# Five projection tiles of a head in five PSUM banks, and the last sum of squares in another bank

### What is the reference?

```python
def prep(hh):
    q, v, zf, zb, g = jnp.split(hh @ w_in, 5, axis=-1)
    q = jax.nn.silu(q.astype(F32))

    def forget(z):
        f = lb + (1.0 - lb) * jax.nn.sigmoid(z.astype(F32))
        return _heads(jnp.log(f)), _heads(1.0 - f)
    return _heads(q), _heads(v.astype(F32)), forget(zf), forget(zb), g
...
def step(S, inp):                      # chunks of 64, run forwards and backwards
    qc, kc, gc, vc = inp
    b = jnp.cumsum(gc, axis=2)
    ...
    o = (jnp.einsum('bhts,bhsv->bhtv', scores, vc)
         + jnp.einsum('bhtk,bhkv->bhtv', qc * jnp.exp(b), S))
...
def readout(o, g):
    o = _rms(o.transpose(0, 2, 1, 3), norm_g.reshape(H, V)).reshape(B, T, H * V)
    o = o * jax.nn.silu(g.astype(F32))
    return o.astype(w_out.dtype) @ w_out
```

### Which lines change?

For heads 2 to 15 the first five tiles go to banks 1, 6, 7, 2 and 0, and each waits for what last used its bank: the second inverse root's Ln for bank 1, the first two readouts for banks 6 and 7, the V units for bank 2, and the last Ln for bank 0. The sixth tile goes to bank 1 and waits for the first eviction; from the seventh on the tiles are as before. In all heads but the last the last sum of squares goes to bank 0 instead of bank 6, and waits for the third Ln instead of the first readout. The scores, V units and the modulation product, which use banks 6, 7 and 2 next, wait for the evictions of the tiles there. The arithmetic is the same.

```diff
--- before.py
+++ after.py
@@ -708,6 +708,8 @@
         def pe_wm(e, h):
             e.wait_ge(ld_wm, 16 * (h + 1))
             e.wait_ge(v_v, sum(len(v_units(t)) for t in range(-1, h)) + 2)
+            if h > 0:
+                e.wait_ge(a_ev, 20 * (h + 1) + 4)
             for kc in range(8):
                 mm = e.matmul(pb[2][0:2, :], lhsT=sc2b_t[:, kc::8], rhs=wmod[:, kc, :], start=(kc == 0), stop=(kc == 7))
             mm.then_inc(p_wm, 1)
@@ -720,17 +722,31 @@
                 return []
             return [(g, u) for u in (range(5) if s % 2 == 0 else range(5, 9))]
 
+        def pj_bank(h, t):
+            return pb[(1, 6, 7, 2, 0)[t]] if h >= 2 and t < 5 else pb[t % 2]
+
         def pe_proj(e, h, bi, i):
             k = (h * 5 + bi) * 4 + i
             s0, sz = TBS[bi]
             if bi == 0 and i == 0:
                 e.wait_ge(ld_wq, 16 * (h + 1))
-            if k >= 2:
-                e.wait_ge(a_ev, k - 1)
-            if h >= 2 and bi == 0 and i < 2:
-                e.wait_ge(a_rl, 5 * (h - 2) + 3 - i)
+            t = 4 * bi + i
+            if h < 2 or t >= 6:
+                if k >= 2:
+                    e.wait_ge(a_ev, k - 1)
+            elif t == 0:
+                e.wait_ge(a_ev, 20 * h)
+                e.wait_ge(a_rl, 5 * (h - 2) + 2)
+            elif t < 3:
+                e.wait_ge(v_ro, 5 * (h - 2) + t)
+            elif t == 3:
+                e.wait_ge(v_v, sum(len(v_units(r)) for r in range(-1, h - 1)))
+            elif t == 4:
+                e.wait_ge(a_rl, 5 * (h - 1))
+            else:
+                e.wait_ge(a_ev, 20 * h + 1)
             for kc in range(8):
-                mm = e.matmul(pb[k % 2][:, 0:sz], lhsT=wq[:, kc, i * 128:(i + 1) * 128], rhs=hT0[:, kc, s0:s0 + sz],
+                mm = e.matmul(pj_bank(h, t)[:, 0:sz], lhsT=wq[:, kc, i * 128:(i + 1) * 128], rhs=hT0[:, kc, s0:s0 + sz],
                               start=(kc == 0), stop=(kc == 7))
             mm.then_inc(p_pj, 1)
 
@@ -745,6 +761,9 @@
                 e.wait_ge(v_v, k if k >= 9 else k - 3)
             if wm > 0:
                 e.wait_ge(v_wm, wm)
+            if u == 0 and g > 0 or u == 5:
+                if g > 1 or u == 5 and k > 9:
+                    e.wait_ge(a_ev, 20 * (2 * g - 1 + (u == 5)) + 4)
             if 0 < k < 9:
                 e.wait_ge(n_ev, 18)
             for cc in range(2):
@@ -796,8 +815,8 @@
             if q < 2:
                 if h > 0:
                     e.wait_ge(v_ro, 5 * (h - 1) + 1 + q)
-                    if q == 0:
-                        e.wait_ge(a_rl, 5 * h)
+                if 0 < h < NH - 1:
+                    e.wait_ge(a_ev, 20 * (h + 1) + 2 + q)
             else:
                 e.wait_ge(v_P, 9 * h + q - 1)
             Q, K = QQ[h % 2], KK[h % 2]
@@ -849,8 +868,10 @@
                     mm = e.matmul(oc, lhsT=Sbf[di][:, n, :], rhs=Q[:, di, cs], start=False, stop=(di == ds[-1]))
             mm.then_inc(p_o, 1)
 
-        def ss_bank(b):
-            return pb[3][:, 256:512] if b == 3 else pb[(0, 1, 0, 3, 6)[b]]
+        def ss_bank(h, b):
+            if b == 3:
+                return pb[3][:, 256:512]
+            return pb[(0, 1, 0, 3, 0 if h < NH - 1 else 6)[b]]
 
         def pe_ss(e, h, b):
             k = 5 * h + b
@@ -865,8 +886,11 @@
             elif b == 2:
                 e.wait_ge(a_rl, 5 * h + 1)
             elif b == 4:
-                e.wait_ge(v_ro, 5 * h + 1)
-            e.matmul(ss_bank(b)[:, 0:sz], lhsT=ones_bf[:], rhs=osq[k % 2][:, 0:sz], start=True, stop=True).then_inc(p_ss, 1)
+                if h < NH - 1:
+                    e.wait_ge(a_rl, 5 * h + 3)
+                else:
+                    e.wait_ge(v_ro, 5 * h + 1)
+            e.matmul(ss_bank(h, b)[:, 0:sz], lhsT=ones_bf[:], rhs=osq[k % 2][:, 0:sz], start=True, stop=True).then_inc(p_ss, 1)
 
         def pe_heads(e):
             for s in range(-1, NH):
@@ -1129,7 +1153,7 @@
             c0, nc_ = s0 // 128 - TU[u][0], sz // 128
             s4 = su[u].rearrange("p (g c j) -> p g c j", g=4, j=64)
             k = (h * 5 + bi) * 4 + i
-            src = pb[k % 2][:, 0:sz]
+            src = pj_bank(h, 4 * bi + i)[:, 0:sz]
             e.wait_ge(p_pj, k + 1)
             if i == 0:
                 if h > 0:
@@ -1207,7 +1231,7 @@
             elif b >= 2:
                 e.wait_ge(g_S, 34 * h + 34)
                 e.wait_ge(v_T, 34 * h + 34)
-            e.activation(out=r, in_=ss_bank(b)[:, 0:sz], func=AF.Ln, bias=EPS, scale=1.0 / 128).then_inc(a_rl, 1)
+            e.activation(out=r, in_=ss_bank(h, b)[:, 0:sz], func=AF.Ln, bias=EPS, scale=1.0 / 128).then_inc(a_rl, 1)
             e.wait_ge(a_rl, k + 1)
             e.activation(out=r, in_=r, func=AF.Exp, scale=-0.5).then_inc(a_rt, 1)
 
```

### What does the profiler show before the change?

The page is one execution under the profiler, slowest core; times in us unless marked ns, Lnnn a source line. Parts: engine busy times, 40 slices in busy tenths (PEclk is TensorE's granted clock), DMA queues, the critical chain, the costliest instruction groups (busy, mean ns, idle before and its releaser), DMA issues.

```text
span 2014.3 us, 34777 instructions; the slowest of 8 cores (2003.3 to 2014.3 us)
## 1 busy us (share of the span) xinstructions
PE 1639.1 (81%) x10464; PEld 864.4 (43%) x10464; DVE 1511.2 (75%) x1957; ACT 1367.5 (68%) x1715; POOL 396.1 (20%) x746
## 2 busy tenths in 40 slices
PE   2789888898889878898887799877777786876787
PEld 0355555555555455554554544432232232322333
DVE  2765777776776768776777677559989999997887
ACT  2765766666676667767677233378999999998722
POOL 1002122221122122221222300002422324223000
PEclk9699999999999999999998799888889898888889
DMA  9311342223412333123323855222232322315337
GB/s 198 108 32 30 58 71 43 40 49 60 70 28 45 56 55 58 34 29 60 50 40 90 189 178 202 68 32 32 33 41 32 45 29 32 53 17 162 89 105 214
DMA packets 128782, 143.85 MB, mean 71 GB/s; under 512 B 100292, under 2 KB 100420, under 8 KB 124758
## 3 DMA queue, kind: packets, MB, share of 16 engines
q0 software_dynamic: 44224, 54.53, 18.7%
q1 hardware_dynamic: 81304, 78.69, 13.9%
q10 hardware_dynamic: 3072, 8.39, 1.3%
HBM read 164.20 MB, written 40.30 MB: 102 GB/s over the span
## 4 chain that ended last, share of the span: by engine, by line
PE 45%; ACT 20%; issue 17%; DVE 14%; POOLq 2%; POOL 1%; DVEq 1%; ACTq 0%; DMA 0%; SPq 0%
PE ps L733 19%; PE ps L629 6%; PE ps L671 5%; PE ps L936 4%; PE ps L972 3%; ACT arena L1300 3%; PE ps L995 3%; ACT arena L1169 2%; ACT L1137 2%; DVE arena L1589 2%; POOLq L467 2%; DVE arena L1758 2%; ACT arena L1175 1%; DVE arena L1598 1%; DVE arena L1514 1%
## 5 line engine op out<-in xcount | busy, mean ns | idle before, releaser
L733 PE MATMUL ps<-arena 128*128 128x512 bf16 (+1 forms) x2560 | 560.8, 372 | 54.5 <-ACT arena L1137 49.6
L733 PEld LDWEIGHTS ps<-arena 128*128 128x128 bf16 x2560 | 245.8, 101 | 314.3 <-issue 110.5
L512 POOL TENSOR_SCALAR arena<-arena,small 128x128 bf16<-128x128 f32 x544 | 190.7, 372 | 544.5 <-DVE arena L1514 302.4
L995 PE MATMUL ps<-arena 128*128 128x512 bf16 (+1 forms) x640 | 176.7, 396 | 55.0 <-ACT arena L1300 50.5
L936 PE MATMUL ps<-arena 128*128 128x512 bf16 (+1 forms) x640 | 152.6, 405 | 59.8 <-DVE arena L1685 56.9
L1146 ACT ACTIVATE arena<-ps 128x512 f32<-128x512 f32 (+1 forms) x160 | 86.4, 551 | 165.1 <-PE ps L733 163.3
L1300 ACT ACTIVATE arena<-ps,rgvh 128x512 f32<-128x512 f32 (+1 forms) x320 | 180.0, 655 | 11.4 <-PE ps L995 7.8
L1514 DVE SCALAR_TENSOR_TENSOR arena<-arena,small,ps 128x128 f32<-128x128 f32 x512 | 144.4, 341 | 38.6 <-PE ps L785 35.3
L1530 DVE TENSOR_TENSOR arena<-ps,mask 128x512 bf16<-128x512 f32 x144 | 93.0, 682 | 94.0 <-PE ps L812 93.7
L753 PE MATMUL ps<-arena 128*128 128x256 bf16 x1152 | 140.6, 277 | 15.2 <-DVE arena L1522 15.2
L972 PE MATMUL ps<-arena 128*128 128x512 bf16 x512 | 125.2, 402 | 31.0 <-ACT arena L1315 31.0
(11 more groups left out here) (176 smaller groups left out, 3215.1 us busy)
## 6 DMA issues: line engine op xcount, KB each, us to landing
arena<-hgw POOLq DMA_DIRECT2D x16, 1024.0 KB, 8.9
arena<-adaw POOLq DMA_DIRECT2D x12, 1024.0 KB, 10.4
arena<-x SPq DMA_DIRECT2D x4, 2048.0 KB, 35.7
arena<-rgw POOLq DMA_DIRECT2D x32, 256.0 KB, 6.9
arena<-x SPq DMA_DIRECT2D x16, 512.0 KB, 5.2
x<-arena SPq DMA_DIRECT2D x16, 512.0 KB, 3.0
arena<-x SPq DMA_DIRECT2D x64, 128.0 KB, 4.2
out<-arena ACTq DMA_DIRECT2D x64, 128.0 KB, 2.8
```

The lines of the kernel that those rows point to most:

```text
L512: e.tensor_scalar(out=Sbf[di][:, n, :], in0=Tst[di][(j - 1) % 4], scalar1=RV[d][:, n:n + 1], scalar2=1.0, op0=ALU.mult, op1=ALU.mult).then ...
L733: mm = e.matmul(pb[k % 2][:, 0:sz], lhsT=wq[:, kc, i * 128:(i + 1) * 128], rhs=hT0[:, kc, s0:s0 + sz], start=(kc == 0), stop=(kc == 7))
L995: mm = e.matmul(PU[u % 3][:, 0:sz], lhsT=axb[hh % 2][:, (axi * 2 + d) * 2 + ic, ao * 128:(ao + 1) * 128], rhs=xcb[hh % 2][:, ic, s0:s0 + s ...
```

### How fast was the old version?

| | before |
|---|---|
| time, median of 3 runs | 2016.94 us (2015.63 to 2018.35) |
| the profiled execution | 2015.84 us, its slowest core's span 2014.3 us |
| granted TensorE clock, mean of the eight cores | 0.918 to 0.921 of full |
| TensorE (PE) busy | 1639.1 us, 81% of the span |
| VectorE (DVE) busy | 1511.2 us, 75% |
| ScalarE (ACT) busy | 1367.5 us, 68% |
| GpSimd (POOL) busy | 396.1 us, 20% |
| projection matmuls, L733 | 560.8 us, 2560 of them, first at 80.3 us, last at 1091.7 us |

### What was expected?

The prediction took TensorE's waits at head borders, for ScalarE's first eviction and VectorE's first readout, as the bound: 8 x 5.0 + 6 x 1.2 = 47 us, cut to 41 for new waits, giving 1976 us, range 1962 to 1998.

### Faster or slower?

Change in run time: -2.5%.

| | before | after |
|---|---|---|
| time, median | 2017.64 us of 4 runs | 1965.90 us of 4 runs (1962.65 to 1972.21) |
| ratio after to before | | 0.9751, 95% interval 0.9719 to 0.9782 |
| the profiled execution | 2015.84 us | 1972.21 us |
| spans of the eight cores, mean | 2008.4 us | 1958.5 us |
| granted TensorE clock, mean by core | 0.918 to 0.921 | 0.922 to 0.926 |

The kernel became about 50 us faster (2.5%).

A forecast was written before the change was run, and what follows sets the result against it.

The forecast's parts named there:

- the first eviction: At head borders TensorE's third projection tile waits for ScalarE to empty a bank, 49.6 us in all; removed at 14 borders.
- The second wait: At borders without a last V unit the last sum of squares waits for VectorE's first readout, 22.8 us; would go.
- The border without a last V unit: Earlier last sum, no 2.17 us pause, probably no slow restart: six tiles end 5.0 us sooner, at eight borders.
- The new wait that the prediction named: At the border, keys and readouts on VectorE may not be ready for the earlier transposes; no separate size.
- The border with a last V unit: TensorE is itself late there, so only its pause of 1.17 us goes; counted as 1.2 us at six borders.
- The count of the borders: Of 14 changed borders, eight lack a last V unit and six have one: 8 x 5.0 + 6 x 1.2 = 47 us.
- The 6 us taken off for new waits: Part of the 47 us returns as new waits at the busy border, so 41 us off is likeliest.
- the second slow restart: After the border's pause four tiles took 8.75 us, 7.07 at the other border; the slowness probably goes with the pause.
- The sum of squares: At borders without a last V unit the last sum could start when the last square ends, near 659.9 instead of 661.1.

### Why was the prediction right, and where it was off?

The main cause of the measured outcome is that, at the border between two heads, TensorE works on five projection tiles of the next head while ScalarE is still at the last head's exponentials, inverse roots, rates and table load. Before, it had banks for two and stood still until ScalarE evicted the first; four tiles then stood between that eviction and the transposes, the next work of the head. The stretch from ScalarE's rates (its last small exponential) to the first transpose fell from 10.01 to 6.36 us, mean of the borders before heads 2 to 15, while the two other stretches of a head changed by 0.18 and 0.04 us. With these tiles alone, and the last sum of squares left as it was, the kernel took 1974.71 us, a ratio of 0.9779; the whole change gave 1965.90 us and 0.9751.

**What bounds the kernel there.** The prediction said that TensorE waits at the head borders for the first eviction and, at half of them, with the last sum of squares for a readout on VectorE, and that both waits would go. The first did: on the slowest core TensorE waited 49.6 us for that eviction before and 19.0 us after. Only 31.5 of the 49.6 us, which the prediction put at the borders, stood at the fourteen that the change touches; most of what is left stands elsewhere. The second wait, 22.8 us, went in name, but the sums of squares now wait 37.4 us for their squares where they had waited 20.8 us: the time in front of the last sum fell only from 2.93 to 1.98 us a border. The prediction did not count the total: it took 1.2 us a border, up to the end of the square, and 0.95 us could be had.

**The border without a last V unit, forecast at 5.0 us.** (A V unit is a piece of the product V; at every other border one stands right ahead of the last sum of squares.) At the border that the forecast was read from, the stretch from the sum of squares to the sixth tile shrank by 5.7 us (16.6 to 10.9). As a mean of such borders the stretch from rates to transposes gave 4.2 us (9.77 to 5.54). The 5.0 us were read from a costly example: before the change the four tiles behind the first eviction were slow there, 8.75 us, and the border took 10.86 us, as 20 of the 56 of this kind did on the eight cores; at the other 36 they ran at full clock and it took 9.17 us. The new wait that the prediction named, for keys and readouts on VectorE, came only at 20 of 56 borders and is 0.18 us as a mean.

**The border with a last V unit, forecast at 1.2 us: this term was mis-sized.** It gave 3.1 us (10.24 to 7.17). The forecast took only the pause of 1.17 us from one border, and there the four tiles behind the pause ran at full clock, 7.07 us. That was the cheap minority of its kind: 21 of 56 borders, with pauses of 0.9 to 1.4 us. At the other 35 the pause was 2.8 to 4.4 us and the tiles were slow, 8.75 us.

**The count of the borders, eight and six: wrong.** The border before head h is the tail of step h - 2, so heads 2 to 15 have seven of each kind; the tail of step 14, which has no V units, comes before no head. With the right count and the forecast sizes the sum is 7 x 5.0 + 7 x 1.2 = 43 us; with the measured sizes it is 7 x 4.2 + 7 x 3.1 = 51 us. The wrong count had added 4 us, and so it hid by luck a part of what the second term lacked.

**The 6 us taken off for new waits.** They came as 0.18 us a head ahead of the rates (2.5 us in all) and as 0.18 us in front of the transposes at one kind of border (1.3 us), some 4 us together. The second kind of border gave more than they took. So 1976 us was 10 us too slow, inside its range of 1962 to 1998.

**The clock.** The prediction held that the second slow restart would probably go with the pause. At the one border without a last V unit that it was read from, the granted clock was 0.84 of 2.4 GHz before (a mix of the two levels) and 1.00 after. For all borders it went only in part: over the 16 us ahead of the first transpose, the mean granted clock rose from 0.85 to 0.93 at the borders without a last V unit and from 0.89 to 0.92 at the others, and the full clock was held throughout at 22 and 8 of 56. The projection matmuls' mean fell from 372 to 365 ns. "TensorE: Matmul & The Clock Gate" of the Trainium skill, in "A second HAM failure mode: psum-queue depth-cycling", has a kernel that cycles through PSUM banks so that TensorE idles between groups and the clock goes up and down; this case's traces agree: with three tiles ahead, 3 tiles took 5.34 us ahead of a pause of 3.08 us and 7.03 us behind it. The clock is the smaller part. With thrown-away matmuls in the pause and no tile ahead, slow borders fell from 55 to 22 of 112, and the kernel took 0.9973 of its time (0.9953 to 0.9993), some 5 us less. Had all borders taken the 9.17 us of those at full clock, it would be 12 us of the 50, an estimate from the traces.

**The sum of squares.** The prediction gave it 1.2 us at eight borders. Alone, moved into another bank in the kernel before, where it could start 0.66 us sooner, it gave nothing: 2022.81 us in the one run that can be compared, beside 2015.53 to 2025.18 us of the kernel before, and those borders took 10.19 us from rates to transposes where they had taken 9.77. TensorE only waited longer for the first eviction, 59.0 us in all against 49.6. On top of the tiles it is worth (6.29 - 5.54) x 7 = 5 us at the borders without a V unit and loses (7.17 - 6.93) x 7 = 2 us at the others; the two ratios' intervals overlap, so that some 3 us is an estimate from the traces and not a measured difference. The two kernels differ in the banks of the second and the fifth tile as well.

**The number of banks.** With three tiles ahead the kernel took 1997.84 us (0.9888), 22.6 us off for one more bank; two more banks bring 28 us beyond it. The third tile gave 1.67 us a border, close to its own 1.8 us at full clock, although the tiles behind the pause were still slow at 51 of 112 borders. The fourth and fifth together gave 1.98 us, less than their own 3.5 us, since now the start of TensorE's own run of six tiles, and at some borders VectorE, sets when the transposes begin.

What stays open is how much a sixth tile ahead would bring. After the change every border with a V unit, and 36 of the 56 others, are ended by TensorE's own work, and the remaining 20 by VectorE's readouts, so the traces speak for little, but it wasn't run.

### What carries over to other kernels?

When an engine pauses at every turn of a loop because a slow stretch of another engine holds its buffers, count the tiles that stand behind the first release: moving them ahead of it, into banks that are free just then, takes their time off the loop, up to the point where the engine's own run of tiles, or a third engine, becomes the last. The total of a wait is not what its removal gives: of the 22.8 us here, 2.93 us a border, 0.95 us could go before another wait stood in its place, and alone even that was worth nothing, as the engine only came earlier to the next wait. Ask what would end next, and what the engine would do with the time. And size a term from several turns of the loop, as one turn may be the cheap half of two cases, and count the turns of each kind from the loop's indices.

### What did the runs show of the hardware?

Restarts come in two sizes and little between. Before the change a border took 9.2 or 10.9 us from rates to transposes, 57 and 55 times of 112, with the same instructions. The 1.7 us are the four tiles at 7.07 or 8.75 us. Which one it is does not follow from the kind of border alone (35 of 56 with a last V unit were slow, 20 of 56 without), and it is often the same on most cores at one border. Nor does it follow from the pause alone: at the borders with a last V unit, pauses of 0.9 to 1.4 us were followed by full clock and those of 2.8 to 4.4 us by slow tiles, but at the others pauses of 2.2 us came ahead of both, and some of 2.7 us ahead of full clock.

Bringing TensorE earlier to a wait can cost clock: with the sum of squares moved alone, two tiles ran at full clock at one border (3.61 us) and the four behind the longer pause of 4.57 us took 9.17 us, more than the 8.75 us of the kernel before.

Removing the pause does not by itself keep the clock up. With five tiles ahead there is no pause between the tiles, only the one ahead of the last sum of squares stays (1.98 us as a mean). The six tiles of a border without a last V unit then took 10.5 to 10.9 us at 22 of 56 borders and 12.0 us and more at 34.
